# Far token tiles in three spaced transfers, first turns evicted by VectorE, and the norms' turns of two later stages moved to other banks and steps

### Which function is being tuned?

```python
def ffn_half(x, g, w_gu, w_d):
    return x + 0.5 * swiglu(rmsnorm(x, g), w_gu, w_d)
...
        hp = ffn_half(xp, g_ffn1[l], w_ffn1_gu[l], w_ffn1_d[l])
        up, qp, kp, vp = mix_inputs(hp, g_mix[l], w_in[l])
        zero_state = jnp.zeros((xp.shape[0], N_SSM_GROUPS, SSM_STATE), F32)
        yp_ssm, rep, imp = s5_mixer(up, zero_state, zero_state, *ssm)
        yp_att = diff_attn_prompt(qp, kp, vp, lam, lam_init, g_subln[l])
        hp = hp + merge_groups(yp_ssm, yp_att, w_out[l])
        mkp, mvp = mem_kv(mem_prompt, g_mem[l], w_ck[l], w_cv[l])
        hp = hp + cross_attend(hp, g_cross[l], w_cq[l], w_co[l], mkp, mvp)
        xp = ffn_half(hp, g_ffn2[l], w_ffn2_gu[l], w_ffn2_d[l])
...
```

### What does the change do?

- Opening loads: tiles 4 to 7 are asked for once the fourth tile was squared (before: the second and the third). Tiles 8 to 16, nine transfers that were released by the fourth unit of the first FFN, become three (4, 4 and 1 tiles), released by units 8, 20 and 32, counted from zero.
- First turns: the banks of tiles 0 to 3 are put back by VectorE, under a signal of its own (`n_xd`), and no longer by ScalarE.
- Reload of the spilled tiles: the same tiles in another order and other parts.
- Output projection: the cross norm's gain is asked for before the memory's tokens, and already when the last sample slot of attention is done. The memory's two tiles are scaled, turned and put back later, in banks 2 and 3 (before: bank 7, with all others). The cross turns of odd tiles below 15 use bank 4, the others bank 7, and ScalarE puts each back one tile earlier.
- Cross attention: square, scale, turn and put of the second FFN's tiles 0 to 7 come once in two output steps (before: in each), from step 12 to step 30.

```diff
--- before.py
+++ after.py
@@ -70,7 +70,7 @@
 
 ENGINE_SIGNALS = [
     "const_pool", "const_dve",
-    "n_sq", "n_ln", "n_rs", "n_tok", "n_tr", "n_xn", "g_mm", "g_put",
+    "n_sq", "n_ln", "n_rs", "n_tok", "n_tr", "n_xn", "n_xd", "g_mm", "g_put",
     "f_gate", "f_up", "f_silu", "f_mul", "f_down", "f_res",
     "m_mm", "m_put_dve", "m_put_act", "kv_mm", "kv_put", "kv_tok",
     "s_tr", "s_v", "s_a", "s_e", "s_c", "s_x", "s_tmm", "s_tput", "s_gput", "s_gmm", "s_z", "s_outs",
@@ -320,7 +320,8 @@
     def sync_program(self, e):
         self.sp_load_x(e, 0, 1)
         self.sp_gain_row(e)
-        self.sp_load_x(e, 1, 17)
+        self.sp_load_x(e, 1, 8)
+        self.sp_load_far(e)
         self.sp_s5_small(e)
         self.sp_gain(e, "m")
         self.sp_spill(e, 0)
@@ -406,13 +407,21 @@
     def sp_load_x(self, e, i0, i1):
         G = self.G
         for i in range(i0, i1):
-            if i >= 8:
-                G["f_up"].wait_ge(e, (1, 0, 3, 0))
-            elif i >= 4:
-                G["n_sq"].wait_ge(e, ("f1", i // 2 - 1))
-            g = G["d_x%d" % (i if i < 4 else 4 if i < 8 else 5)]
-            src = self.xp[i * 128:(i + 1) * 128, :] if i < 16 else self.xs[:, :]
-            e.dma_start(out=self.hT[:, i * 1024:(i + 1) * 1024], in_=src).then_inc(g.sem, g.up(i))
+            if i >= 4:
+                G["n_sq"].wait_ge(e, ("f1", 3))
+            g = G["d_x%d" % (i if i < 4 else 4)]
+            e.dma_start(out=self.hT[:, i * 1024:(i + 1) * 1024], in_=self.xp[i * 128:(i + 1) * 128, :]).then_inc(g.sem, g.up(i))
+
+    def sp_load_far(self, e):
+
+        G = self.G
+        for k, (i, n) in enumerate(((8, 4), (12, 4), (16, 1))):
+            hc, b = self.ffn_pairs(1, 0)[(8, 20, 32)[k]][:2]
+            G["f_up"].wait_ge(e, (1, 0, hc, b))
+            g = G["d_x5"]
+            src = self.xp[i * 128:(i + n) * 128, :] if i < 16 else self.xs[:, :]
+            e.dma_start(out=self.hT[:, i * 1024:(i + n) * 1024].rearrange("p (t c) -> p t c", c=1024),
+                        in_=src.rearrange("(t p) c -> p t c", p=128)).then_inc(g.sem, g.up(i))
 
     def sp_gain(self, e, what):
 
@@ -420,7 +429,7 @@
         if what == "m":
             G["n_tok"].wait_ge(e, ("f1", 16))
         if what == "c":
-            G["a_pv"].wait_ge(e, len(self.slots()) - 1)
+            G["a_pv"].wait_ge(e, max(i for i, it in enumerate(self.slots()) if it[0] != "p"))
         if what == "f2":
             G["n_tok"].wait_ge(e, ("c", 15))
         src = bass.AP(tensor=self.W[{"f1": "g_ffn1", "m": "g_mix", "c": "g_cross", "f2": "g_ffn2"}[what]].tensor, offset=0, ap=[[0, 128], [1, 1024]])
@@ -510,7 +519,11 @@
                                ).then_inc(G["n_tok"].sem, G["n_tok"].up((what, t)))
 
     def turn_bank(self, what, t):
-        if what in ("c", "mem") or what == "f2" and t < 8:
+        if what == "mem":
+            return 2 + (t - 17)
+        if what == "c":
+            return 4 if t % 2 and t < 15 else 7
+        if what == "f2" and t < 8:
             return 7
         return 6 + t % 2
 
@@ -524,7 +537,7 @@
             G["const_dve"].wait_ge(e, "idb")
         b = self.turn_bank(what, t)
         if b in self.turned:
-            G["n_xn"].wait_ge(e, self.turned[b])
+            G["n_xd" if self.turned[b] in (("f1", 0), ("f1", 1), ("f1", 2), ("f1", 3)) else "n_xn"].wait_ge(e, self.turned[b])
         G["n_tok"].wait_ge(e, (what, t))
         x = self.tile_x(what, t)
         ptv = self.ps[b].bitcast(BF16)
@@ -540,6 +553,13 @@
         e.activation(out=self.tile_x(what, t), in_=self.ps[self.turn_bank(what, t)].bitcast(BF16).rearrange("p (k c) -> p k c", c=128), func=AF.Copy
                      ).then_inc(G["n_xn"].sem, G["n_xn"].up((what, t)))
 
+    def dve_turned(self, e, what, t):
+
+        G = self.G
+        G["n_tr"].wait_ge(e, (what, t))
+        e.tensor_copy(out=self.tile_x(what, t), in_=self.ps[self.turn_bank(what, t)].bitcast(BF16).rearrange("p (k c) -> p k c", c=128)
+                      ).then_inc(G["n_xd"].sem, G["n_xd"].up((what, t)))
+
     def last_tile(self, c0):
         return min(c0 // 128 + 3, 16)
 
@@ -552,15 +572,15 @@
         for t in range(4):
             self.act_square(e, "f1", t)
             self.act_rates(e, "f1", t, 1)
-            if t >= 1:
-                self.act_turned(e, "f1", t - 1)
-        self.act_turned(e, "f1", 3)
 
     def dve_load_x(self, e):
         self.dve_alibi_set(e)
         self.dve_gain_row(e)
         for t in range(4):
             self.dve_scale(e, "f1", t)
+            if t >= 1:
+                self.dve_turned(e, "f1", t - 1)
+        self.dve_turned(e, "f1", 3)
         self.dve_alibi(e)
 
 
@@ -650,7 +670,10 @@
                 G["d_wg%d" % (hp % 2)].wait_ge(e, (f, si, hp))
                 if len(ring) >= 2:
                     G["f_silu"].wait_ge(e, ring[-2])
-                G["n_xn"].wait_ge(e, ("f%d" % f, self.last_tile(c0)))
+                if f == 1 and c0 == 0:
+                    G["n_xd"].wait_ge(e, ("f1", 3))
+                else:
+                    G["n_xn"].wait_ge(e, ("f%d" % f, self.last_tile(c0)))
                 for kc in range(KC):
                     m = e.matmul(pg[:, 0:w], lhsT=gv[:, kc, j * 128:(j + 1) * 128],
                                  rhs=self.fm(self.xn, kc, c0 - s0, c1 - s0, nc_), start=kc == 0, stop=kc == KC - 1)
@@ -1097,8 +1120,8 @@
         for half, (t0, t1) in enumerate((((0, 4), (4, 8)), ((8, 12), (12, 17)))[si]):
             e.dma_start(out=self.hsc[:, t0 * 1024:t1 * 1024], in_=self.hT[:, t0 * 1024:t1 * 1024]).then_inc(g.sem, g.up((si, half)))
 
-    RELOAD = [(((15, 17),), None), (((0, 3),), None), (((8, 10),), None), (((3, 4), (10, 11)), 7), (((4, 5), (11, 12)), 14),
-              (((5, 6), (12, 13)), 22), (((6, 7), (13, 14)), 29), (((7, 8), (14, 15)), 31)]
+    RELOAD = [(((15, 17),), None), (((0, 2),), None), (((2, 3), (8, 9)), 2), (((9, 10), (3, 4)), 9), (((10, 11), (4, 5)), 14),
+              (((11, 12), (5, 6)), 22), (((12, 13), (6, 7)), 29), (((13, 15), (7, 8)), 31)]
 
     def sp_reload(self, e):
         G = self.G
@@ -1934,8 +1957,8 @@
             self.pe_proj_tile(e, 2, n)
             if n >= 5 and n % 2 == 1:
                 self.pe_turn(e, "c", self.cross_tile((n - 5) // 2))
-            if n in (12, 14):
-                self.pe_turn(e, "mem", 11 + n // 2)
+            if n in (20, 22):
+                self.pe_turn(e, "mem", 7 + n // 2)
 
     def cross_tile(self, i):
         return 16 if i == 0 else i - 1
@@ -1975,8 +1998,8 @@
                 self.dve_attn_turn(e, self.LAST[0], self.LAST[1])
             if n >= 3 and n % 2 == 1:
                 self.dve_scale(e, "c", self.cross_tile((n - 3) // 2))
-            if n in (8, 10):
-                self.dve_scale(e, "mem", 13 + n // 2)
+            if n in (16, 18):
+                self.dve_scale(e, "mem", 9 + n // 2)
 
     def act_proj(self, e):
         G = self.G
@@ -1985,15 +2008,15 @@
             G["p_res"].wait_ge(e, (2, t, 1))
             self.act_square(e, "c", t)
             self.act_rates(e, "c", t, 1)
-            if i == 3:
+            if i >= 1:
+                self.act_turned(e, "c", self.cross_tile(i - 1))
+            if i in (4, 6):
                 G["d_mraw"].wait_ge(e, 0)
-                self.act_square(e, "mem", 17)
-                self.act_square(e, "mem", 18)
+                self.act_square(e, "mem", 15 + i // 2)
+            if i == 6:
                 self.act_rates(e, "mem", 17, 2)
-            if i in (6, 7):
-                self.act_turned(e, "mem", 11 + i)
-            if i >= 2:
-                self.act_turned(e, "c", self.cross_tile(i - 2))
+            if i in (9, 10):
+                self.act_turned(e, "mem", 8 + i)
 
     def dve_proj_tile(self, e, which, n):
         G = self.G
@@ -2655,12 +2678,12 @@
 
     def sp_mem(self, e):
         G = self.G
+        self.sp_gain(e, "c")
         G["a_pv"].wait_ge(e, len(self.slots()) - 1)
         e.dma_start(out=self.mraw[:, :].rearrange("p (t c) -> p t c", c=1024), in_=self.memp.rearrange("(t p) c -> p t c", p=128)
                     ).then_inc(G["d_mraw"].sem, G["d_mraw"].up(0))
         src = bass.AP(tensor=self.W["g_mem"].tensor, offset=0, ap=[[0, 128], [1, 1024]])
         e.dma_start(out=self.gM[:, :], in_=src).then_inc(G["d_gm"].sem, G["d_gm"].up(0))
-        self.sp_gain(e, "c")
         self.sp_gain(e, "f2")
         for i, n in enumerate(self.MEM):
             wi, half, tt = n // 4, n // 2 % 2, n % 2
@@ -2911,9 +2934,9 @@
                     G["c_o"].wait_ge(e, (23, 1))
                     G["c_rln"].wait_ge(e, 23)
                 self.pe_proj_tile(e, 3, n)
-                if 14 <= n < 22:
+                if n >= 15 and n % 2 and n < 31:
                     G["c_kput"].wait_ge(e, 5)
-                    self.pe_turn(e, "f2", n - 14)
+                    self.pe_turn(e, "f2", (n - 15) // 2)
 
     def act_cross(self, e):
         G = self.G
@@ -2929,19 +2952,19 @@
```

(18 more changed lines are left out.)

### What does the profiler show before the change?

The page is one execution under the profiler, slowest core; times in us unless marked ns, Lnnn a source line. Parts: engine busy times, 40 slices in busy tenths (PEclk is TensorE's granted clock), DMA queues, the critical chain, the costliest instruction groups (busy, mean ns, idle before and its releaser), DMA issues.

```text
span 1840.2 us, 30687 instructions; the slowest of 8 cores (1818.3 to 1840.2 us)
## 1 busy us (share of the span) xinstructions
PE 1699.0 (92%) x11223; PEld 871.4 (47%) x11375; DVE 702.4 (38%) x1466; ACT 700.3 (38%) x1228; POOL 210.9 (11%) x285
## 2 busy tenths in 40 slices
PE   5899999999998999897888879998799999999998
PEld 2344445554444454454655435444344444455543
DVE  3122222342237967433675445135422122222242
ACT  5112412213222444677777745345311131111241
POOL 2112000110028201110110000000011200011000
PEclk9899999999999989899997989999899999999999
DMA  7987806553018623974876224510346790255331
GB/s 141 169 102 94 119 12 138 69 70 46 1 26 219 82 55 118 190 97 102 116 122 123 69 44 84 114 25 1 46 58 86 96 139 1 29 65 68 49 146 58
DMA packets 188864, 156.00 MB, mean 85 GB/s; under 512 B 16083, under 2 KB 173469, under 8 KB 187806
## 3 DMA queue, kind: packets, MB, share of 16 engines
q0 software_dynamic: 153296, 92.20, 37.8%
q1 hardware_dynamic: 35422, 61.82, 11.6%
HBM read 211.65 MB, written 33.51 MB: 133 GB/s over the span
## 4 chain that ended last, share of the span: by engine, by line
PE 83%; ACT 5%; DMA 4%; issue 4%; DVE 3%; SPq 0%; ACTq 0%; DVEq 0%; POOL 0%; POOLq 0%
PE pp L687 17%; PE pp L655 17%; PE pp L662 17%; PE pp L1953 5%; PE pp L863 5%; PE pp L2394 3%; PE pp L2843 3%; PE pp L1047 3%; PE pp L2333 2%; PE pp L532 2%; ACT P L2464 2%; DMA wu<-w_ffn_gu 1%; DMA ktok<-ck 1%; PE pp L2885 1%; DMA wg<-w_ffn_gu 1%
## 5 line engine op out<-in xcount | busy, mean ns | idle before, releaser
L655 PE MATMUL pp<-xn,wg 128*128 128x512 bf16 (+1 forms) x1720 | 358.9, 348 | 13.7 <-DMA wg<-w_ffn_gu 8.4
L662 PE MATMUL pp<-xn,wu 128*128 128x512 bf16 (+1 forms) x1729 | 357.8, 347 | 3.8 <-DMA wu<-w_ffn_gu 2.2
L687 PE MATMUL pp<-wd,h 128*128 128x512 bf16 x1463 | 324.7, 379 | 5.5 <-DVE h L772 3.8
L772 DVE TENSOR_TENSOR h<-pp,sg 128x512 bf16<-128x512 f32 (+1 forms) x220 | 134.6, 612 | 492.3 <-PE pp L662 469.5
L705 ACT ACTIVATE sg<-pp 128x512 bf16<-128x512 f32 (+1 forms) x220 | 117.3, 533 | 511.0 <-PE pp L655 509.0
L655 PEld LDWEIGHTS pp<-xn,wg 128*128 128x128 bf16 x1760 | 159.6, 98 | 179.4 <-issue 15.6
L662 PEld LDWEIGHTS pp<-xn,wu 128*128 128x128 bf16 x1760 | 159.6, 98 | 170.2 <-issue 5.3
L687 PEld LDWEIGHTS pp<-wd,h 128*128 128x128 bf16 x1496 | 145.0, 98 | 174.4 <-issue 5.0
L2464 ACT ACTIVATE P<-pp,kb 128x768 bf16<-128x768 f32 (+2 forms) x204 | 162.6, 829 | 45.9 <-PE pp L2333 28.9
L786 DVE SCALAR_TENSOR_TENSOR hT<-pp,hT 128x512 f32<-128x512 f32 x68 | 47.0, 692 | 241.6 <-PE pp L687 236.8
L617 POOL DMA_DIRECT2D wg<-w_ffn_gu x44 | 39.1, 889 | 798.3 <-PE pp L662 698.4
(11 more groups left out here) (325 smaller groups left out, 1832.2 us busy)
## 6 DMA issues: line engine op xcount, KB each, us to landing
wg<-w_ffn_gu POOLq DMA_DIRECT2D x44, 512.0 KB, 7.9
wu<-w_ffn_gu POOLq DMA_DIRECT2D x44, 512.0 KB, 10.0
hT<-xp SPq DMA_DIRECT2D x16, 512.0 KB, 9.4
ktok<-ck POOLq DMA_DIRECT2D x16, 512.0 KB, 10.4
vtc<-cv POOLq DMA_DIRECT2D x16, 512.0 KB, 8.1
yp<-yst SPq DMA_DIRECT2D x16, 512.0 KB, 2.6
hsc<-hT SPq DMA_DIRECT2D x3, 2048.0 KB, 8.4
wd<-w_ffn_d POOLq DMA_DIRECT2D x22, 256.0 KB, 11.0
```

The source lines that it names most:

```text
L655: m = e.matmul(pg[:, 0:w], lhsT=gv[:, kc, j * 128:(j + 1) * 128], rhs=self.fm(self.xn, kc, c0 - s0, c1 - s0, nc_), start=kc == 0, stop=kc ...
L662: m = e.matmul(pu[:, 0:w], lhsT=uv[:, kc, j * 128:(j + 1) * 128], rhs=self.fm(self.xn, kc, c0 - s0, c1 - s0, nc_), start=kc == 0, stop=kc ...
L687: m = e.matmul(pt[:, :], lhsT=self.fm(self.h1, hc, t * 128 - s0, t * 128 - s0 + 128, nc_), rhs=wv[:, hc, :], start=hc == 0, stop=hc == NHC ...
L772: e.tensor_tensor(out=self.fm(self.h1, hc, c0 - s0, c1 - s0, s1 - s0), in0=self.ps[2 * r + 1][:, 0:w], in1=self.sg[r][:, 0:w], op=ALU.mult ...
```

### What were the times without the change?

| | us |
|---|---|
| median of 3 runs | 1841.99 (1840.55 to 1845.16) |
| profiled execution, its own time | 1841.74 |
| its span, slowest core | 1840.2 |
| spans of the other cores | 1818.3 to 1837.1 |
| TensorE busy (PE) | 1699.0 (92%) |
| VectorE busy (DVE) | 702.4 (38%) |
| ScalarE busy (ACT) | 700.3 (38%) |
| GpSimd busy (POOL) | 210.9 (11%) |

### What was expected?

TensorE was taken to bound the kernel almost everywhere, leaving only waits in three stretches and the low clock behind them: 11, 15 and 8 make 34, less 3, so 1841.99 - 31 = 1811 us, range 1797 to 1826.

### What happened to the run time?

| | before | changed |
|---|---|---|
| median, us | 1841.27 | 1814.74 |
| profiled execution, us | 1841.74 | 1810.12 |
| spans of the cores, us | 1818.3 to 1840.2 | 1792.3 to 1808.6 |

A forecast was written before the change was run, and what follows sets the result against it.

The forecast's parts named there:

- The opening: First FFN's start: later far tiles win 7 of 8.4 us, first turns 1, clock behind the wait 3; sum 11 us.
- The first turns on VectorE: Opening: moving them shortens the lead-in, but the up weights then end the wait; 1 us.
- The output projection: Memory turns' own banks, alternate banks and eviction one unit earlier remove about 12 us, clock returns 3; sum 15 us.
- The clock's part: Output projection: granted clock of 0.79 over 20 us cost 4.2 us, of which 3 return.
- The end of cross attention: Turns two units apart save 6 of TensorE's 6.4 us wait for ScalarE, plus 2 of 3.4 us clock; sum 8 us.
- The 3 us for waits that come back: Whole kernel: 3 us taken off the summed gain for waits that reappear on the next releaser.
- The other way round: 2 MB transfers starve gate slices, mraw holds ScalarE in projection, about 15 us each; 1842 us or above; within 0.3% 0.04, slower 0.02.

### Why was the prediction right on the whole and wrong at the opening?

**The whole.** The forecast was 1811 us; 1814.74 were measured (ratio 0.9845, 0.9815 to 0.9875). The main cause of the gain is the output projection, from a median over the cores of 89.9 to 67.8 us, and in it the turns of the memory's two tiles: banks of their own for these, with nothing else changed, took the stage from 89.9 to 79.0. Cross attention's end gave 10.4 us, and the opening took 7.1 back. The opening's miss of 18 us one way was made up by 7 in the projection, 2 in cross attention, 5 in attention, for which nothing was forecast, and the 3 held back: that the sum came out near is luck, though the direction of the gain and its largest term are not.

**The opening: forecast 11 us less, measured 7.1 more. This step failed.** It was argued that releasing the far token tiles later would remove 7 of the 8.4 us that TensorE waits for the third load of gate weights (ahead of the ninth unit, a unit being a gate and an up product of 128 hidden columns by 512 tokens), and the low clock behind it. That wait did fall, to 2.5 us on the slowest core, but the sum of the waits for weights behind the first unit did not: a median of 7.9 us over the cores before, and of 7.9 after. What was left out is what the released transfers meet next, and what stands behind them:

- *The queue's order.* The S5 parameters' nine small loads stand behind the far tiles on SyncE's queue. Before, the last was issued at 53 us; with the last far transfer gated on unit 32 it was issued at 165 us, and TensorE, which turns the parameters behind unit 33, waited 5.5 to 7.3 us on every core, then ran eight products at 1.2 GHz (3.62 us for 1.89 on the slowest core). With nothing but these loads moved ahead of the far tiles the first FFN fell from 545.3 to 537.9 us; the wait alone, 6.2 us in the median, is most of that. The three gates were read in the diff; the instruction behind them was not.
- *The burst.* Four tiles in one transfer are 2 MB beside the next weights. Up products waited up to 4.8 us there. With the parameters first and the same bytes sent as nine transfers three units apart, the waits for weights fell from a median of 8.6 to 4.0 us and the first FFN from 537.9 to 531.4. So spacing the far tiles was a sound idea, worth about 7 us against the 538.2 us of the kernel before, and about 9 against the 540.2 of the changed kernel with the token loads of before; the size of the steps and the loads behind them hid it. Whether the size of a transfer or the even spread does it was not tried.
- *The first turns on VectorE.* The forecast gave 1 us for them. On the slowest core, which is core 2 before and core 4 in the changed kernel, the first gate product started 4 us sooner and the up product at the same time, since its weights landed at the same time. TensorE's timeline there, before and changed:

```profile
22.66 3.57 PE L655 MATMUL pp<-xn,wg 128*128 128x512 bf16 x8 [1.27 <-ACT xn L540]
28.43 1.89 PE L662 MATMUL pp<-xn,wu 128*128 128x512 bf16 x7 [2.20 <-DMA wu<-w_ffn_gu]
...
46.20 1.89 PE L655 MATMUL pp<-xn,wg 128*128 128x512 bf16 x8 [1.73 <-ACT xn L540]
```

```profile
18.68 3.24 PE L678 MATMUL pp<-xn,wg 128*128 128x512 bf16 x8 [0.94 <-DVE xn L560]
28.41 3.50 PE L685 MATMUL pp<-xn,wu 128*128 128x512 bf16 x8 [6.48 <-DMA wu<-w_ffn_gu]
...
47.78 1.89 PE L678 MATMUL pp<-xn,wg 128*128 128x512 bf16 x8 [1.73 <-ACT xn L553]
```

The up product starts at 28.43 and at 28.41 us. In the changed kernel TensorE had waited 6.5 us for it instead of 2.2 and was granted 1.2 GHz for the eight products behind (3.50 us for 1.89): the fifth unit's gate product began at 47.78 us instead of 46.20. Starting sooner towards a wait that ends at the same time gives nothing, and here it cost clock. On two other cores the weights came in time and the up product started at 21.6 and 21.8 us, 7 and 5 us sooner than on the same cores before; on another it started 3 us later. The median over the cores moved by 1 us only (27.6 to 26.6), and the slowest core sets the time.

**The output projection: forecast 15 us, measured 22.1. The mechanism was right and the size was off.** The forecast held the bank that the memory's turns share with the cross turns for the cause, and alternate banks with an eviction one tile earlier for part of the cure. Before, ScalarE's and TensorE's instructions stood so:

```profile
1078.56 1.01 ACT L540 ACTIVATE xnc<-pp 128x1024 bf16<-128x1024 bf16 x1
...
1079.71 0.61 PE L532 MATMUL pp<-idb,mn 128*128 128x128 bf16 x8 [1.65 <-ACT xnc L540]
...
1082.93 1.06 ACT L478 ACTIVATE xnc<-hT 128x1024 bf16<-128x1024 f32 x1 [3.37 <-DVE hT L2002]
...
1084.67 1.01 ACT L540 ACTIVATE mn<-pp 128x1024 bf16<-128x1024 bf16 x1
...
1085.92 1.01 PE L532 MATMUL pp<-idb,xnc 128*128 128x128 bf16 x8 [3.88 <-ACT mn L540]
...
1087.16 1.48 PE L1953 MATMUL pp<-pw,yssT 128*128 128x512 bf16 x3 [0.22 <-issue]
```

TensorE turned a memory tile into bank 7 at 1079.71. ScalarE would put it back only behind the square of the next token tile, and this square waited 3.37 us for that tile's residual, which TensorE had yet to make. The put came at 1084.67, and TensorE, at its next turn into the same bank, had waited 3.88 us and went on at the lower clock (three products in 1.48 us). Two such rounds are the 8.0 us that TensorE waited for the evictions of the memory tiles, and the clock was 0.79 over 20 us. In runs that changed one part each:

- banks 2 and 3 for the memory's turns alone, in the kernel before: 89.9 to 79.0 us;
- the gain's early load alone: 87.2 us. The forecast had no term for it. A scale on VectorE stood waiting for the gain, and the copy behind it held TensorE for 3.1 to 7.1 us; with the gain early the wait was 1.2 us;
- all of the change but the cross turns, which were put back: 69.2 us. So the alternate banks and the earlier put are worth 1.4 us and not a good part of 12. What lies between 79.0 and 69.2 us is the gain and the memory's later steps together; by difference the later steps, with the memory's squares taken apart on ScalarE, are some 7 us, which no run tried alone.

One reading was wrong besides. Of the 6.8 us of waits for the evictions of cross tiles, counted to the projection, 2.5 lie behind it, at the start of the queries. They are gone, but a copy by VectorE is waited for in their place, on every core, so the queries took a median of 97.7 us before and 97.8 after. On the slowest core, before and changed:

```profile
1138.70 0.61 PE L532 MATMUL pp<-idb,xnc 128*128 128x128 bf16 x8 [2.54 <-ACT xnc L540]
```

```profile
1119.42 1.05 PE L2866 MATMUL pp<-xnc,cw 128*128 128x128 bf16 x16 [2.29 <-DVE qc L3004]
```

The clock's part was 0.79 over 20 us, of which the forecast took 3 us back; in the changed kernel the stage runs at 1.00, on the slowest core.

**The end of cross attention: forecast 8 us, measured 10.4.** The 6.4 us of waits for ScalarE's evictions are gone, and of the 2.5 us for VectorE's scales 1.2 are left. The clock rose from 0.83 to 0.97 in the stretch from 1290 to 1310 us, though the two stretches hold different work, as the changed kernel is 20 to 30 us ahead there. The term was 2.4 us short; no run took it apart.

**The 3 us for waits that come back** were too few: 2.3 us came back at the start of the queries, and at the opening more than the whole gain.

**The other way round**, 2 MB transfers that starve the gate slices and the memory's tokens that hold ScalarE, was half right. The starving was there (of up weights more than of gate weights) and cost some 6 us, not 15; the memory's tokens, asked for at 1047 us and squared at 1072 on the slowest core, held nothing.

**What stays open.** Attention came out 4.9 us shorter in the changed kernel. In all runs its median over the cores lies between 277.0 and 282.6 us. The kernels with the reload order of before took 280.5 to 282.6, those with the new order 277.0 to 280.4; what differs in the rows is mostly waits for the cached keys, 2.3 to 9.9 us on every core before and none on five cores after (1.4 to 4.2 us on the others). But the changed kernel with the parameters first has no such wait on any core and took 280.4 us, so these waits are not the whole of it, and the cause is not shown. The reload order was not tried alone.

The Trainium skill, in "DMA: Bandwidth & Descriptors", section "Issuing engines are not separate DMA queues", says that transfers started by different engines end up on the same 16 DMA engines and interleave there. The traces agree: weights asked for by GpSimd came late beside token tiles asked for by SyncE, and sending these as 512 KB transfers in place of 2 MB ones took the median sum of the waits for weights from 8.6 to 4.0 us.

### What carries over to other kernels?

When a gate on a queue moves, read what stands behind it in that engine's program and when each of these is wanted: here nothing waited for the late far tiles themselves, and the small loads behind them cost 7.4 us. A turn into a bank whose put stands on another engine behind work that waits for TensorE's own next product is a loop, seen here as a wait of about 4 us in each of two rounds; a bank of its own took these waits away, and that alone was half of the stage's gain. Shortening the work ahead of a load paid little here, since the load landed no sooner.

### What did the runs show of the hardware?

In three profiled executions on one chip, pairs of cores were granted a third level of clock for about 160 us of the input projection's stage: 0.81. (On a second chip only the mean clocks of pairs of cores, 0.96, and spans some 24 us longer point to it.) In the changed kernel with the opening loads of before, cores 0 and 3 from 560 to 740 us read:

```profile
560.00:740.00 180.00, 168.62 (x1288) 87.10 (x1285) 143.48 (x277) 76.14 (x146) 47.31 (x62) 0.98 0.48 115
...
560.00:740.00 180.00, 169.42 (x1133) 83.60 (x1132) 125.94 (x218) 60.68 (x111) 49.52 (x70) 0.81 0.46 100
```

Both cores were busy for nearly the whole of it, yet core 3 did 1133 products where core 0 did 1288, and its stage took 238.3 us against 211.5. Neighbours 2 and 3 had it, cores 0 and 1 of the same die did not; in the other two executions it was two pairs each, 2 and 3 with 6 and 7, and 0 and 1 with 6 and 7. It is neither 1.2 nor 2.4 GHz; products of 512 columns took a mean of 436 ns against 379 between 600 and 650 us.

The Trainium skill, in "TensorE: Matmul & The Clock Gate", section "Seeing it yourself", tells of a peak-current limiter that takes a die to 13/16 of its clock, 1.95 GHz, once three of its cores run dense products. The level agrees with the 0.81 here. That it takes the whole die does not agree with this stretch: two of its four cores stayed at 0.95 or more, and the other die's four, at the same products, were at 0.95 to 0.98. It does agree with another execution, the one of 2094.16 us in the result: there all four cores of one die had mean granted clocks of 0.82 and spans of 2079.8 to 2092.6 us, and the other die's four 0.98.
